# Opening of a two-layer transformer trunk: one load queue in order of use, modulation on TensorE alone, first units by chunks

### Which function is being tuned?

```python
ml_all = (silu(c) @ w_mod + b_mod).reshape(b, 1, 9, 1024)      # the same with c_ctx for context tokens
def modulate_in(x, g, shift, scale):
    return rmsnorm(x, g) * (1 + scale) + shift
xl = xl + 0.5 * ml[2] * swiglu(modulate_in(xl, g[0], ml[0], ml[1]), f_in[0], f_out[0])
def swiglu(y, w_in, w_out):
    a, gt = jnp.split(y @ w_in, 2, axis=-1)
    return (silu(a) * gt) @ w_out
```

### What does the change do?

All loads of the opening stand in SyncE's queue in the order in which they are used: condition, biases, gains, `x` in eight chunks with a semaphore each, the weights of the first pair, the eight blocks of `w_mod` in the order (0, 4), (1, 5), (2, 6), (3, 7), and then the constants that only later stages read. A pair of blocks holds shift and scale of two feature chunks. TensorE multiplies all eight blocks, in four steps of two blocks: two steps after the norm's column sums, one after the first chunk of the first pair, one after its third. VectorE makes the scale of two feature chunks at a time and finishes each chunk of `y`, latent and context tokens together. The first pair takes both units chunk by chunk over all 768 tokens. GpSimd fetches the next block of `w_mod` only after the last of the eight is in. Semaphore names and the counts that follow from them are left out below.

```diff
     mod_turn = outs[:, 2 * MOD_COLS:4 * MOD_COLS].rearrange("p (t c) -> p t c", t=2)
-    mod_start_ps = ps[:, 3072:3072 + 4 * DC].rearrange("p (c t) -> p c t", t=2)
+    first_ps = [ps[:, at:at + 8].rearrange("p (w c t) -> p w c t", w=2, t=2) for at in (3072, 3584, 2048, 2560)]
     slot_free = ["slot_free0", "slot_free1"]
...
-        return p.after_norm and isinstance(i, int) and i == 0
+        return p.after_norm and p is not PHASES[0] and isinstance(i, int) and i == 0
...
                 sp.dma_start(dst, src).then_inc(sems[name], 16)
-            load(cvec[:, :, :], cond, "cond")
-            load(mod_bias[:, :, :], b_mod)
-            load(x[:, :, :], xT, "x_in")
-            load(gain[:, :, :], gains)
-            load(gain_f[:, :], g_final)
-            load(ident[:, :], consts[0])
-            load(pairsum[:, :], consts[1])
-            load(backward[:, :], consts[2])
-            load(mask[:, :, :], masks)
-            load(cvecs[:, :, :, :], conv_vec)
-            load(ctaps[:, :, :, :], conv_taps)
-            load(sub_g[:, :], subln)
-            load(lam_rows[:, :, :, :], lam_in.partition_broadcast(P))
...
+            load(cvec[:, :, :], cond, "cond")
+            load(mod_bias[:, :, :], b_mod, "first_in")
+            load(gain[:, :, :], gains, "first_in")
+            for m in range(DC):
+                load(x[:, m, :], xT[:, m, :], f"x_in{m}")
+            for s in range(2):
+                fetch(PHASES[0], 0, s, wait=False)
+            for j in range(MOD_FIRST // 2):
+                for b in (j, MOD_FIRST // 2 + j):
+                    load(mod_start[:, b, :, :], w_mod[b], f"mod_first{b}")
+            load(gain_f[:, :], g_final)
+            load(ident[:, :], consts[0])
+            load(pairsum[:, :], consts[1])
+            load(backward[:, :], consts[2])
+            load(mask[:, :, :], masks)
+            load(cvecs[:, :, :, :], conv_vec)
+            load(ctaps[:, :, :, :], conv_taps)
+            load(sub_g[:, :], subln)
+            load(lam_rows[:, :, :, :], lam_in.partition_broadcast(P))
             for p in PHASES:
-                if p is PHASES[0]:
-                    for s in range(2):
-                        fetch(p, 0, s, wait=False)
                 if p.name == "mix_out":
...
-                        pool.wait_ge(sems["affine"], 2 * DC * (norms[0] - 1) + DC + m - 1)
+                        pool.wait_ge(sems["affine"], 2 * DC * (norms[0] - 1) + DC + m - 1 if norms[0] > 1 else 2 * m - 2)
                     pool.tensor_tensor(sq[m % 2][:, a:b], x[:, m, a:b], rstd[:, a:b], ALU.mult).then_inc(sems["normed1"], 1)
             norms = [0]
+            normalize(TOK)
+            pool.wait_ge(sems[f"mod_first{MOD_FIRST - 1}"], 16)
             fetch_mod(MOD_FIRST, wait=False)
-            normalize(TOK)
             fetched = MOD_FIRST + 1
...
-            for b in range(MOD_FIRST):
-                act.dma_start(mod_start[:, b, :, :], w_mod[b]).then_inc(sems[f"mod_first{b}"], 16)
+            def first_y():
+                (a0, b0, _), (a1, b1, _) = halves(TOK)
+                for m in range(DC):
+                    buf = (act_buf, hid_buf)[m % 2]
+                    if m % 2 == 0:
+                        t.wait("first_scale")
+                    t.wait("normed0")
+                    if m >= 2:
+                        act.wait_ge(sems["y_lo"], 2 * m - 2)
+                    act.activation(buf[:, a0:b0], sq[m % 2][:, a0:b0], ACT.Identity, bias=mod_vec[:, 0, m:m + 1],
+                                   scale=scale1[:, 0, m:m + 1]).then_inc(sems["affine"], 1)
+                    t.wait("affine")
+                    act.activation(y_hi[:, m, a0:b0], buf[:, a0:b0], ACT.Copy).then_inc(sems["y_hi"], 1)
+                    t.wait("normed1")
+                    act.activation(buf[:, a1:b1], sq[m % 2][:, a1:b1], ACT.Identity, bias=mod_vec[:, 1, m:m + 1],
+                                   scale=scale1[:, 1, m:m + 1]).then_inc(sems["affine"], 1)
+                    t.skip("affine")
+                y_made[0] += 2 * DC
             t.wait("cond", 16)
             act.activation(cact[:, :, :], cvec[:, :, :], ACT.Silu).then_inc(sems["cond_silu"], 1)
-            t.wait("x_in", 16)
             t.wait("const_rows", 3)
             for m in range(DC):
+                t.wait(f"x_in{m}", 16)
                 square(x[:, m, :], m % 2, TOK, m - 1 if m >= 2 else None)
             ssq_made[0] += DC - 1
-            root(TOK, 0)
-            root(TOK, 1)
-            t.wait("inputs", 16 * 11)
             for s in range(2):
...
                 act.activation(w_hi[s][:, 0:DC, :], raw[s][:, 0:DC, :], ACT.Copy).then_inc(sems["split_hi"], 1)
-            make_y(0, 0, TOK)
+            root(TOK, 0)
+            root(TOK, 1)
+            first_y()
+            t.wait("inputs", 16 * 9)
...
-            def first_sums(blocks):
-                for j in blocks:
-                    dve.wait_ge(sems[f"mod_first{2 * j + 1}"], 16)
-                    for k in range(DC):
-                        for tok in range(2):
-                            src, c = mod_start[:, 2 * j + 1, k, :], cact[:, tok, k:k + 1]
-                            acc = mod_start_acc[:, j, tok, :]
-                            if k == 0:
-                                ins = dve.tensor_scalar(acc, src, c, None, ALU.mult)
-                            else:
-                                dve.wait_ge(sems["first_step"], MOD_STEPS * j + 2 * k + tok - 1)
-                                ins = dve.scalar_tensor_tensor(acc, src, c, acc, ALU.mult, ALU.add)
-                            ins.then_inc(sems["first_step"], 1)
-            first_sums(range(1))
-            dve.wait_ge(sems["x_in"], 16)
+            def first_split(s):
+                dve.wait_ge(sems["split_hi"], s + 1)
+                dve.tensor_tensor(w_lo[s][:, 0:DC, :], raw[s][:, 0:DC, :], w_hi[s][:, 0:DC, :].bitcast(F32), ALU.subtract).then_inc(sems["split_lo"], 1)
+            def first_mods(j):
+                t.wait("first_sum")
+                part = slice(2 * j, 2 * j + 2)
+                for tok in range(2):
+                    dve.tensor_tensor(mod_vec[:, tok, 0:2 * DC].rearrange("p (w m) -> p w m", w=2)[:, :, part], first_ps[j][:, :, :, tok],
+                                      mod_bias[:, 0, 0:2 * DC].rearrange("p (w m) -> p w m", w=2)[:, :, part],
+                                      ALU.add).then_inc(sems["mod_vec"], 1)
+                dve.wait_ge(sems["mod_vec"], 2 * j + 2)
+                for tok in range(2):
+                    ins = dve.scalar_tensor_tensor(scale1[:, tok, part], mod_vec[:, tok, DC + 2 * j:DC + 2 * j + 2], 1.0,
+                                                   gain[:, 0, part], ALU.add, ALU.mult)
+                ins.then_inc(sems["first_scale"], 1)
+            def first_y():
+                (a0, b0, _), (a1, b1, _) = halves(TOK)
+                for m in range(DC + 1):
+                    if m < DC:
+                        if m % 2 == 0:
+                            first_mods(m // 2)
+                        if m >= 2:
+                            dve.wait_ge(sems["affine"], 2 * m - 3)
+                        dve.tensor_tensor(sq[m % 2][:, a0:b0], x[:, m, a0:b0], rstd[:, a0:b0], ALU.mult).then_inc(sems["normed0"], 1)
+                    if m == 0:
+                        first_split(1)
+                    if m:
+                        t.wait("y_hi")
+                        buf = (act_buf, hid_buf)[(m - 1) % 2]
+                        dve.tensor_tensor(y_lo[:, m - 1, a0:b0], buf[:, a0:b0], y_hi[:, m - 1, a0:b0].bitcast(F32),
+                                          ALU.subtract).then_inc(sems["y_lo"], 1)
+                        dve.wait_ge(sems["affine"], 2 * m)
+                        dve.tensor_copy(y_hi[:, m - 1, a1:b1], buf[:, a1:b1]).then_inc(sems["first_hi"], 1)
+                        t.wait("first_hi")
+                        dve.tensor_tensor(y_lo[:, m - 1, a1:b1], buf[:, a1:b1], y_hi[:, m - 1, a1:b1].bitcast(F32),
+                                          ALU.subtract).then_inc(sems["y_lo"], 1)
+                t.skip("affine", 2 * DC)
+                y_made[0] += 2 * DC
+            t.wait("first_in", 32)
             for m in range(DC - 1):
...
             squares_made[0] += DC
-            first_sums(range(1, 2))
+            first_split(0)
             invert_root(TOK, 0)
             invert_root(TOK, 1)
-            first_sums(range(2, MOD_FIRST // 2))
-            dve.wait_ge(sems["inputs"], 16 * 11)
+            first_y()
+            dve.wait_ge(sems["inputs"], 16 * 9)
             blocks = ident[:, :].rearrange("p (a q) -> p a q", q=QUAD)
...
             dve.tensor_copy(quadsum[:, :, :], mod_turn[:, 0:1, 0:QUAD].to_broadcast([P, P // QUAD, QUAD])).then_inc(sems["quadsum"], 1)
-            for s in range(2):
-                dve.wait_ge(sems["split_hi"], s + 1)
```

(64 more changed lines are left out.)

### What does the profiler show before the change?

One profiled execution on the slowest core, in us unless ns is written; L12 is line 12 of the kernel. 1 busy time (PEld: TensorE's weight loads), 2 busy tenths in 40 slices (PEclk: granted clock), 3 DMA queues, 4 the chain that ended last, 5 costly groups with the idle time before them and its releaser, 6 DMA issues.

```text
span 2987.6 us, 40119 instructions
## 1 busy us (share of the span) xinstructions
PE 2813.4 (94%) x14866; PEld 2539.3 (85%) x14866; DVE 1714.7 (57%) x2888; ACT 853.4 (29%) x1145; POOL 290.7 (10%) x279
## 2 busy tenths in 40 slices
PE   6999999989987799999999899999997987899998
PEld 5999999979844589999999799999986944688887
DVE  7766667669636557766776772222247737633334
ACT  3221122241345442211222422112233256432222
POOL 0000000015322110000000100000004223000000
PEclk8999999999997899999999999999998998999999
DMA  5333233321211013333332232111212311123232
GB/s 205 103 130 131 94 133 125 122 72 56 60 32 46 29 43 124 115 133 107 119 133 107 78 112 72 63 57 63 73 54 86 81 27 41 57 91 104 87 103 80
DMA packets 63377, 264.97 MB, mean 89 GB/s; under 512 B 8881, under 2 KB 11825, under 8 KB 53681
## 3 DMA queue, kind: packets, MB, share of 16 engines
q1 hardware_dynamic: 50608, 180.17, 18.4%
q0 software_dynamic: 11520, 75.11, 7.7%
q10 hardware_dynamic: 1152, 8.39, 0.7%
HBM read 252.89 MB, written 2.10 MB: 85 GB/s over the span
## 4 chain that ended last, share of the span: by engine, by line
PE 83%; DVE 9%; ACT 4%; issue 2%; POOL 1%; DMA 1%; ACTq 0%; SPq 0%; DVEq 0%; POOLq 0%
PE ps L1525 75%; DVE conv_acc L1260 2%; PE ps L1716 1%; PE ps L1782 1%; POOL e_sb L631 1%; DVE w_lo L1008 1%; PE ps L1764 1%; DVE rstd L1061 1%; PE ps L1724 1%; DVE nmax L1366 1%; DMA x<-in_xT 1%; PE ps L1747 1%; DVE y_hi L1097 1%; DVE e_sb L1393 1%; DVE mod_start_acc L1458 1%
## 5 line engine op out<-in xcount | busy, mean ns | idle before, releaser
L1525 PE MATMUL ps<-y_hi,w_hi 128*128 128x384 f32 (+2 forms) x3184 | 906.8, 348 | 71.8 <-DVE w_lo L1008 34.3
L1525 PE MATMUL ps<-y_hi,w_lo 128*128 128x384 f32 (+2 forms) x3184 | 894.8, 344 | 0.0
L1525 PE MATMUL ps<-y_lo,w_hi 128*128 128x384 f32 (+2 forms) x3184 | 894.2, 344 | 0.0
L1525 PEld LDWEIGHTS ps<-y_hi,w_hi 128*128 128x128 f32 x3184 | 583.3, 190 | 114.3 <-issue 44.8
L678 ACT ACTIVATE w_hi<-w_raw 128x1024 fp32r<-128x1024 f32 (+1 forms) x290 | 326.6, 1128 | 1037.1 <-PE ps L1525 1037.1
L1525 PEld LDWEIGHTS ps<-y_lo,w_hi 128*128 128x128 f32 x3184 | 587.1, 190 | 22.3
L1525 PEld LDWEIGHTS ps<-y_hi,w_lo 128*128 128x128 f32 x3184 | 586.8, 190 | 21.0 <-issue 0.5
L1008 DVE TENSOR_TENSOR w_lo<-w_raw,w_hi 128x1024 fp32r<-128x1024 f32 (+1 forms) x290 | 386.2, 1332 | 304.1 <-ACT w_hi L678 300.8
L1023 DVE SCALAR_TENSOR_TENSOR mod_acc<-mod_raw,cact,mod_acc 128x256 f32<-128x256 f32 x896 | 360.1, 477 | 0.0
L1525 PE MATMUL ps<-h_hi,w_hi 128*128 128x384 f32 (+2 forms) x1254 | 354.0, 341 | 0.0
L1525 PE MATMUL ps<-h_hi,w_lo 128*128 128x384 f32 (+2 forms) x1254 | 351.4, 339 | 0.0
(11 more groups left out here) (171 smaller groups left out, 1970.9 us busy)
## 6 DMA issues: line engine op xcount, KB each, us to landing
w_raw<-in_w_up SPq DMA_DIRECT2D x176, 512.0 KB, 3.7
mod_raw<-in_w_mod POOLq DMA_DIRECT2D x64, 1024.0 KB, 5.1
w_raw<-in_w_down SPq DMA_DIRECT2D x64, 704.0 KB, 4.1
w_raw<-in_w_in SPq DMA_DIRECT2D x36, 512.0 KB, 3.6
mod_start<-in_w_mod ACTq DMA_DIRECT2D x8, 1024.0 KB, 22.1
w_raw<-in_w_out SPq DMA_DIRECT2D x16, 512.0 KB, 4.1
stack<-qk_hi SPq DMA_DIRECT2D x48, 96.0 KB, 2.1
band<-in_rpb POOLq DMA_DIRECT2D x16, 224.0 KB, 6.6
```

The source lines that it names most:

```text
L1525: mm = pe.matmul(slot[s][:, at:at + b - a], w[s][:, k, :], r[:, k, a:b], start=(opens and n == 0), stop=(closes and n == 2))
```

### How fast was the old version?

| what | value |
|---|---|
| time, median of 3 (lowest to highest) | 2988.89 us (2987.81 to 2989.41) |
| profiled execution, its own time | 2989.28 us |
| its span in the profile | 2987.6 us |
| TensorE matmul busy | 2813.4 us, 94% |
| weight load of TensorE, VectorE, ScalarE, GpSimd busy | 85%, 57%, 29%, 10% |
| mean granted TensorE clock | 0.969 of full speed |
| whole `x` in SBUF | 21.2 us |
| last sum of squares ready, on VectorE | 29.1 us |
| reciprocal root of all tokens ready | 40.2 us |

### Did it help?

The edit hardly moved the run time (+0.32%).

| | before | after |
|---|---|---|
| median | 2987.76 us (2985.55 to 2991.14, 10 runs) | 2997.3 us (2995.0 to 3000.94, 10 runs) |
| profiled execution, its own time | 2989.28 us | 2996.11 us |
| span of the profile | 2987.6 us | 2994.4 us |
| TensorE matmul busy | 2813.4 us | 2824.1 us |
| VectorE busy | 1714.7 us | 1692.5 us |

The ratio is 1.0032 (95% interval 1.0023 to 1.0042): the change made the kernel 9.5 us slower.

The account below looks back on a forecast made before the run. TensorE's order was to bound the opening: steps and chunks to 50 us, then VectorE's 8.5 us and TensorE's eighth chunk, ending the first pair at 60 to 65 instead of 79.2. Saving 17 us gave 2972 us, range 2965 to 2981.

Parts of the forecast that it names:

- the price of a step: Modulation products in the opening: two blocks are 32 small products; 64 took 11.56 us, so 6 to 7 us.
- the forecast end of the first pair: End of the opening on TensorE: 60 to 65 us instead of 79.2, saving 14 to 19 us.
- the strongest way to the other side: Small products hold TensorE's clock at 0.50: start 14, sums 4, steps 28, chunks 33.6, together 80 us; kernel 2990 us.
- The load order: Start of the opening: x in at about 12 us, not 21.2, and sums of squares ending near 14.
- what the opening gains or loses passes through whole: After the first pair TensorE works back to back, 16.76 us a pair, so the opening's saving reaches the total whole.
- TensorE's order would set the end: First pair on TensorE: two steps until 27, first chunk to 31, third step 38, two chunks 43, fourth step 50.
- The tail after the last step: End of the first pair: VectorE finishes the last chunks, 8.5 us, then TensorE does the eighth.
- the expected gain: Whole kernel, from a shorter opening: 14 to 19 us saved, 17 in the middle, giving 2972 us.

### Why the forecast of a gain was wrong

**The main cause.** The change took the modulation of the first norm from two engines, which worked side by side, to TensorE alone, on the path on which everything else of the opening now waits. The sixteen modulation chunks became 256 small TensorE instructions, 46.7 us in a row or between the first products, most of them at half clock; before, there were 128 of them, and half of those were done by 28.0 us, ahead of the norm's column sums. With half of those instructions left out the kernel took 2968.7 us instead of 2997.3, 28.6 us less; with the four scale blocks accumulated on VectorE again, and the load order and the walk by chunks kept, 2984.2 us, 13.1 us less and 0.18% faster than the kernel before (ratio 0.9973 to 0.9992). So this move lost more than the rest of the change won.

**The step that failed: the price of a step.** The forecast took a step of two blocks for 32 small products and read 6 to 7 us from a row of the profile before in which 64 took 11.56. But the row counts instructions, and each of these float32 products leaves two: the four even blocks of before are 4 x 2 x 8 = 64 products in the program and 128 instructions in the profile. The row of 64 was a whole step, 11.56 us, not two of them. The four steps were counted at about 26 us and took 24.61 + 13.44 + 8.68 = 46.7; that is 20.7 of the 26 us between the forecast end of the first pair (62) and the measured one (87.8). Read as a whole step, the same row gives 4 x 11.56 = 46.2. Most of the rest, 4.8 us, are the column sums themselves: the forecast had them end near 18 and yet the first two steps, 12 to 14 us behind them on the same engine, end at 27 and not at 30 to 32.

**What the steps did to the clock.** The forecast priced the steps from a row that ran partly at full clock, and named the small products' holding the clock at half as the strongest way to the other side, with 2990 us. That came true: the clock stood at 0.50 from about 22 to 66 us and again from about 73 to 80. A small instruction is 0.1 us at full clock (twenty in 2 us) and about 0.2 us at half (eleven in 2 us). With seven eighths of the same multiplications made by holding the two condition columns and streaming the weights' columns, TensorE ran at full clock and the kernel took 2973.8 us, 23.5 us less, though without turning these sums back to where they are read. The two causes overlap, so 28.6 and 23.5 are not to be added. The Trainium skill, "TensorE: Matmul & The Clock Gate", Part 1, says that "the default state is throttled, and activity releases the throttle". The traces agree where dense products run (0.50 at 64 to 66 and 0.92 at 66 to 68 us, within 6.6 us of unit products); they also show that a TensorE that is busy for all of the time with small products and their weight loads goes down to 0.50 (74 to 76 us).

**The forecast's own way to the other side was right in its cause and wrong in its sum.** For a clock held at half it had 28 us for the steps and 33.6 for the eight chunks of the first pair. The steps took 46.7, by the same wrong count; the chunks' products took 21.7, since the clock came back to 1.00 in two of their three stretches. The two errors hid each other in part: 80 us forecast, 87.8 measured. That its 2990 us lie near the measured 2997.3 is therefore partly luck.

**What was right.** The load order: the column sums were forecast to begin near 14 and began at 14.5 us, and with the modulation weights loaded through a second queue again the kernel took 3015.6 us, 18.3 us more, by a start 18.8 us later (some of that is the form of this run, in which `x` came in at 29.2 us, 8 us later than in the kernel before). That what the opening gains or loses passes through whole: the second pair started 8.6 us later and the kernel took 9.5 us more, and in the five kernels made from the changed one the start of the second pair moved by -28.8, -11.8, +18.3, +19.0 and -22.3 us and the time by -28.6, -13.1, +21.0, +18.3 and -23.5 (half of the products left out, scale blocks on VectorE, dense products added, second queue, operands exchanged). That TensorE's order would set the end.

**What was right by luck.** The tail after the last step was forecast at about 10.6 us, 8.5 of VectorE on the last chunks and 2.1 of TensorE on the eighth, and measured 11.06. But it was TensorE's alone: five chunks without a wait, the first 3 us of them at half clock.

**Where the expected gain went.** It was there, as a start of the norm's column sums on TensorE at 14.5 us in place of 29.2, and was paid out again as small products. VectorE, which had carried half of the modulation before, now waits 38.4 us in the opening for TensorE to do that work.

### What carries over to other kernels?

Before work is moved to the engine that will be alone on the path, count what it adds there in the profile's own unit: check an instruction count of the trace against the number of calls in the program before a price is taken from it. Work that a second engine does side by side with the first can be cheaper there even where it is slow: the four scale blocks take about 27 us on VectorE, and giving them back to it made this kernel 13.1 us shorter, though VectorE then stood on the path until 42 us. Where products have two moving columns, look at which operand streams: with seven eighths of them made by holding the two columns and streaming the weights, TensorE kept its clock and the kernel was 23.5 us shorter, without the turn that a full version needs and whose cost was not tried.

### What did the hardware show that was not expected?

A TensorE with no idle time in the profile fell from the full clock to half during small products: 1.00 at 70 to 72 us, 0.50 at 74 to 76 us. One dense product of 512 columns after every second small one did not hold it: the clock fell to 0.50 near 26 us all the same, and the kernel took 3018.3 us instead of 2997.3. What it is in the small products that lets the clock fall was not tried further.

The clock column says nothing of the time before its first change. It shows 1.00 from the start, but TensorE's timeline of the kernel after (start us, us, engine, line, operation) has the column sums at two speeds:

```profile
16.37 1.91 PE L1581 MATMUL ps<-sq,ones_r 128*128 128x512 f32 x2
18.07 0.82 PE L1581 MATMUL ps<-ssq,ones_r 128*128 128x256 f32 x2
18.73 0.59 PE L1581 MATMUL ps<-sq,ones_r 128*128 128x256 f32 x2
19.17 1.06 PE L1594 MATMUL ps<-cact,mod_start 128*128 128x2 f32 x9
```

By the starts, two instructions of 512 columns take 1.70 us (18.07 - 16.37) and the last two of 256 take 0.44 (19.17 - 18.73): half the columns in a quarter of the time. So the engine ran at half speed until about 18 us, while the column read 1.00.
